# Expert tiles listed by half-shifted jobs, with three buffers for activations, gate columns and row indices

### Which function is being tuned?

```python
D_MODEL, BATCH, SEQ, D_FF, N_EXPERTS, TOP_K = 1024, 8, 2048, 2816, 8, 2

def _swiglu(h, wg, wu, wd):
    return (jax.nn.silu(h @ wg) * (h @ wu)) @ wd

def _moe_swiglu(h, router_w, wg, wu, wd):
    t = h.reshape(b * s, d)
    logits = (t @ router_w).astype(jnp.float32)
    top_v, top_i = lax.top_k(logits, TOP_K)
    w = jax.nn.softmax(top_v, axis=-1)
    gates = jnp.einsum('nk,nke->ne', w, jax.nn.one_hot(top_i, N_EXPERTS, dtype=jnp.float32)).astype(h.dtype)
    out = jnp.zeros_like(t)
    for e in range(N_EXPERTS):
        out = out + gates[:, e:e + 1] * _swiglu(t, wg[e], wu[e], wd[e])
    return out.reshape(b, s, d)

# each layer, for latent tokens and (layer 0) for 256 context tokens:
#   x = x + gate * mixer(adaln(x))        mixer: attention, convolution and Fourier head groups, one projection
#   x = x + gate * channel_mixer(adaln(x)) dense SwiGLU in layer 0, the experts above in layer 1
```

### What does the change do?

A function `jobs()` lists the pairs of tile and chunk, and the engines' programs follow that list. The preparation of the next tile is placed at chunk 1 in place of chunk 4. `hTt`, `gt` and `oi` have three buffers instead of two, and move in SBUF. GpSimd issues a finished tile's add after the gather that follows the next job, in place of ahead of it. Left out below are comments, unchanged lines, and lines in which only the names of loop variables change.

```diff
+def jobs():
+    return [(s - c // 3, c) for s in range(NT + 1) for c in (3, 4, 5, 0, 1, 2) if 0 <= s - c // 3 < NT]
...
 TensorE
-    for jn in range(njob + 1):
-        if jn < njob:
-            t, c = jn // NCH, jn % NCH
+    jl = jobs()
+    for jn in range(njob):
+        t, c = jl[jn]
...
-                    x = mm(ps[:, bg, i * TS:(i + 1) * TS], b_[:, dc * nf + i * 128:dc * nf + (i + 1) * 128], K.hTt[t % 2][:, dc, :], dc == 0, dc == 7)
+                x = mm(ps[:, bg, i * TS:(i + 1) * TS], b_[:, dc * nf + i * 128:dc * nf + (i + 1) * 128], K.hTt[t % 3][:, dc, :], dc == 0, dc == 7)
...
         if jn >= 1:
...
+            down(jn - 1)
-            if c == 4 and t + 1 < NT:
-                prep_h(t + 1)
+        if c == 1 and t + 1 < NT:
+            prep_h(t + 1)
+    down(njob - 1)
...
 ScalarE, prep_h and its place
-            if t >= 2:
-                ac.wait_ge(S["mu"], (t - 2) * NCH + NCH - 1)
-            copy(K.hTt[t % 2][:, half * 4:half * 4 + 4, :],
+            if t >= 3:
+                ac.wait_ge(S["mu"], last_mu[t - 3])
+            copy(K.hTt[t % 3][:, half * 4:half * 4 + 4, :],
...
-        if c == 4 and t + 1 < NT:
+        if c == 1 and t + 1 < NT:
             prep_h(t + 1)
...
 VectorE, prep_h and its place
-        g_, o_ = K.gt[t % 2], K.oi[t % 2]
+        g_, o_ = K.gt[t % 3], K.oi[t % 3]
         ve.wait_ge(S["hld%d" % (t % 2)], t)
-        if t >= 2:
-            ve.wait_ge(S["oadd"], t - 2)
+        if t >= 3:
+            ve.wait_ge(S["oadd"], t - 3)
...
-        if jn < njob and cch == 4 and t + 1 < NT:
-            prep_h(jn // NCH + 1)
+        if jn < njob and cch == 1 and t + 1 < NT:
+            prep_h(t + 1)
...
 GpSimd
-    for jn in range(NT * NCH):
-        t, c = jn // NCH, jn % NCH
+
+    def add_out(t):
+        po.wait_ge(S["yt"], t)
+        po.wait_ge(S["oi"], t)
+        if t >= 1:
+            po.wait_ge(S["oadd"], t - 1)
+        p.indirect_dma_start(K.out_d[:, :], IOA(ap=K.oi[t % 3][:, 0:1], axis=0), K.yt[t % 2][:, 0, :], None, compute_op=ALU.add).then_inc(*S["oadd"].tick(t, by=16))
+
+    full = None
+    for t, c in jobs():
         po.wait_ge(S["md"], t, c)
         gather(t + 1, c)
+        if full is not None:
+            add_out(full)
+            full = None
         if c == NCH - 1:
-            po.wait_ge(S["yt"], t)
-            po.wait_ge(S["oi"], t)
-            if t >= 1:
-                po.wait_ge(S["oadd"], t - 1)
-            p.indirect_dma_start(K.out_d[:, :], IOA(ap=K.oi[t % 2][:, 0:1], axis=0), K.yt[t % 2][:, 0, :], None, compute_op=ALU.add).then_inc(*S["oadd"].tick(t, by=16))
+            full = t
+    add_out(full)
...
 buffers
-    K.gt = [small("gt%d" % i, [128, NS, 4]) for i in range(2)]
-    K.oi = [small("oi%d" % i, [128, NS], I32) for i in range(2)]
+    K.gt = [at(F + 86528 + 32 * i, "gt%d" % i, [128, NS, 4], F32) for i in range(3)]
+    K.oi = [at(F + 86624 + 32 * i, "oi%d" % i, [128, NS], I32) for i in range(3)]
-    K.hTt = [at(F + 16384 + 4096 * i, "hTt%d" % i, [128, 8, TS], BF16) for i in range(2)]
+    K.hTt = [at(F + 16384 + 2048 * i, "hTt%d" % i, [128, 8, TS], BF16) for i in range(3)]
```

### Where does the old version spend its time?

How to read it: one execution, slowest core, us unless ns; L and a number is a source line. 1 busy time by engine, 2 the same in 40 slices (tenths; PEclk the granted TensorE clock), 3 DMA queues, 4 the chain that set the end, 5 groups by cost and what they waited for, 6 DMA issues and landing times.

```text
span 3439.1 us, 67317 instructions; the slowest of 8 cores (3395.0 to 3439.1 us)
## 1 busy us (share of the span) xinstructions
PE 3026.4 (88%) x25821; PEld 1816.6 (53%) x25821; DVE 1321.2 (38%) x2486; ACT 1410.2 (41%) x2021; POOL 535.1 (16%) x547
## 2 busy tenths in 40 slices
PE   4987888888899999887888887399999998999898
PEld 2453333333345554443333333288778877878787
DVE  1667544425543434667444425122122221212121
ACT  2463999994411111554999965011111111111111
POOL 0001010100000000001101104422222222222221
PEclk8998999999999999999999998699999999999999
DMA  9249999995299998726999983614862436263511
GB/s 217 55 93 110 109 108 112 100 109 92 37 147 148 151 147 129 99 65 78 109 108 110 108 132 117 255 30 159 293 209 52 160 94 203 59 221 90 167 29 21
DMA packets 232377, 415.59 MB, mean 121 GB/s; under 512 B 46752, under 2 KB 171424, under 8 KB 223776
## 3 DMA queue, kind: packets, MB, share of 16 engines
q0 software_dynamic: 199536, 343.87, 61.4%
q1 hardware_dynamic: 32528, 67.41, 6.0%
HBM read 1105.17 MB, written 187.20 MB: 376 GB/s over the span
## 4 chain that ended last, share of the span: by engine, by line
PE 64%; ACT 12%; DMA 9%; issue 9%; DVE 4%; SPq 1%; ACTq 0%; DVEq 0%; POOL 0%; POOLq 0%
PE psall L303 64%; ACT pt L878 6%; DMA wb_s<-wsc,wix 6%; DMA xin<-x 2%; ACT rec L878 2%; DVE t L1241 1%; DVE xT L1241 1%; ACT tsq L878 1%; ACT L878 1%; DMA mixd<-og 0%; DVE tmp_0f L1241 0%; SPq L2040 0%; DMA wb_s<-wsc 0%; DMA xin<-ctx 0%; DMA xp<-yd 0%
## 5 line engine op out<-in xcount | busy, mean ns | idle before, releaser
L303 PE MATMUL psall<-hTt,wb_s 128*128 128x128 bf16 x13728 | 819.9, 221 | 47.6 <-DMA wb_s<-wsc,wix 46.6
L303 PEld LDWEIGHTS psall<-hTt,wb_s 128*128 128x128 bf16 x13728 | 798.1, 99 | 98.7 <-issue 57.9
L878 ACT ACTIVATE pt<-psall,rk 128x1024 bf16<-128x1024 f32 (+1 forms) x592 | 621.8, 1091 | 52.7 <-PE psall L303 49.7
L878 ACT ACTIVATE sg<-psall 128x512 f32<-128x512 f32 x234 | 131.5, 562 | 918.9 <-PE psall L303 905.8
L1233 DVE TENSOR_TENSOR aT<-sg,psall 128x512 bf16<-128x512 f32 x234 | 150.4, 643 | 912.3 <-PE psall L303 911.5
L303 PE MATMUL psall<-qf,kf 96*128 96x512 bf16 x1168 | 351.1, 381 | 91.1 <-ACT pt L878 86.9
L303 PE MATMUL psall<-wb_s,aT 128*128 128x512 bf16 x1716 | 408.4, 379 | 0.0
L303 PE MATMUL psall<-hT,wr_s 128*128 128x512 bf16 (+1 forms) x1760 | 356.5, 362 | 10.1 <-ACT hT L878 9.7
L303 PE MATMUL psall<-pt,va 128*128 128x512 bf16 x1168 | 355.6, 382 | 10.1 <-DVE oe L1244 9.4
L1974 POOL DMA_INDIRECT wb_s<-wsc,wix x195 | 194.6, 998 | 754.0 <-PE psall L303 696.7
L303 PEld LDWEIGHTS psall<-hT,wr_s 128*128 128x128 bf16 x1760 | 172.6, 99 | 183.8 <-issue 19.8
(11 more groups left out here) (262 smaller groups left out, 2892.5 us busy)
## 6 DMA issues: line engine op xcount, KB each, us to landing
wsc<-moe_w_gate POOLq DMA_DIRECT2D x40, 1024.0 KB, 34.5
wsc<-moe_w_up POOLq DMA_DIRECT2D x40, 1024.0 KB, 41.9
wsc<-moe_w_down POOLq DMA_DIRECT2D x40, 1024.0 KB, 51.1
wb_s<-wsc SPq DMA_DIRECT2D x5, 3072.0 KB, 14.2
adab<-ada_w POOLq DMA_DIRECT2D x8, 1536.0 KB, 31.2
hs<-zt SPq DMA_DIRECT2D x13, 780.0 KB, 17.9
hld_s<-hs SPq DMA_DIRECT2D x39, 260.0 KB
xin<-x SPq DMA_DIRECT2D x16, 512.0 KB, 15.2
```

The costliest lines, as they stand in the source:

```text
L303: return nc.tensor.matmul(o, lhsT=w, rhs=x, start=start, stop=stop)
L878: return nc.scalar.activation(out=o, in_=x, func=f, scale=scale, bias=bias)
```

### How fast was the old version?

| | |
|---|---|
| median of 3 runs | 3438.78 us (3436.86 to 3444.29) |
| profiled execution's own time | 3440.21 us |
| its span, slowest core (core 1) | 3439.1 us; the cores span 3395.0 to 3439.1 us |
| PE busy | 3026.4 us (88%) |
| DVE, ACT, POOL busy | 1321.2, 1410.2, 535.1 us |
| granted TensorE clock, core 1 | 0.957 of full speed |
| chain that ended last | PE 64%, ACT 12%, DMA 9%, issue 9% |
| 128x128 products on `hTt` | 819.9 us busy, idle before them 47.6 us |
| 128x512 products on `aT` (down) | 408.4 us busy, idle before them 0.0 us |

### What did the forecast say?

TensorE was taken to set the expert stage's time, waiting only for gathered weights. Per switch 2.2 + 0.8 - 0.6 = 2.4 us, at most 17 us over seven, taken as 9 us: 3448 us, range 3435 to 3461.

### Faster or slower?

The kernel now needs 0.87% more time.

The changed kernel took 3467.34 us (median of 8 runs) against 3442.69 us for the kernel before in the same comparison: ratio 1.0087, with a 95% interval of 1.0051 to 1.0122, slower by about 30 us, under 1%. Of the seven runs of the changed kernel that the ratio uses, five took 3458.5 to 3469.8 us and two took 3492.7 and 3495.0 us; by the five alone the loss would be about 21 us. The profiled execution spans 3463.9 us on its slowest core (core 0), 24.8 us more than before.

The account below looks back on a forecast made before the run.

Parts of the forecast that it names:

- the job list is the old one: In the expert stage, chunk 0 of the next tile still follows chunk 5, so no product moves.
- the add pushes the chunks that TensorE waits for: At an expert switch, the add now stands behind chunk 0's gather and ahead of chunk 1, delaying weights; some 2.2 us.
- The add's term: Queue time of the 512 KB add at an expert switch, from chunk 5's expected end 2929.7 to 2931.83: some 2.2 us.
- so I take 9 us: Over seven expert switches at most 17 us; part is absorbed where waits are shorter than in the switch shown, leaving 9 us.
- Preparation, taken as a net 0.2 us for each switch: At each switch the 260 KB sorted-row load costs the stream 0.8 us; transposes filling part of the wait give back 0.6.
- The other side: Add slips into the stream without cost; only transposes and shorter clock recovery count: about 3431 us; faster had chance 0.13.

### Why was the prediction right in its mechanism and wrong in its size?

The main cause of the measured outcome: GpSimd's scattering add of a finished tile, 512 KB, moved from ahead of the next tile's first weight gather to behind it. Where the next tile belongs to another expert, that gather opens a stream of new weights which fills the DMA engines and for which TensorE waits. In the old order the add ran in the empty queue before the stream. In the new order it takes 3 us out of the stream, seven times on each core. With this order alone moved, and nothing else of the change, the kernel took 1.0070 times the time before (1.0032 to 1.0107), 24 us, and where the neighbour core (the other of the pair that slows it when both load weights) streams nothing, the five full chunks took 42.3 us from the first packet to the last instead of 39.0; with it alone put back in the changed kernel, the ratio went from 1.0087 to 1.0022. What is left there, about 8 us, belongs to the rest of the change, the earlier preparation with its new buffers.

- **That the job list is the old one: right.** The products come in the same order, so nothing is shifted by half a tile; a tile without a change of expert takes 29.6 us in both kernels (but for two cores after, with 30.3 us, which were not the slowest), and the down products have 0.0 us of idle time before them in both.
- **That the add pushes the chunks that TensorE waits for: right.** Waits for weights rose from a mean of 30.5 to 47.5 us on a core, and it is in those waits, and behind them, that the time went.
- **The add's term, 2.2 us for each switch: too small.** It was the time from the expected end of chunk 5, half a chunk at 9.35 us for a whole one, to the moment at which the add had landed. That rate came from a stream during most of which the neighbour core streamed too; alone a chunk takes 7.8 us (39.0 us for five), and the last packet of that chunk 5 started at 2927.9 us, not at 2929.7. The add's own packets there start from 2927.3 to 2931.1 us. In the changed kernel three slices of 1 us at 86, 201 and 221 GB/s, where the weights around them move at about 420, show 3 us, and so do the streams with the add alone moved, 42.3 against 39.0 us. With a plain write of the same bytes in the same place the kernel was only 10 us slower than before instead of 30, so much of the price lies in its being an add.
- **That part of the delay is absorbed, "so I take 9 us": this is the step that failed.** The sum had been 2.4 us for each switch and 17 us in all, and was then cut by half because most switches wait less than the one looked at. In fact TensorE waited in every one of the 56 switches, and even the cheapest cost 2.5 us before, so a stream that ends 3 us later went through in full: where the neighbour core streams nothing, a switch cost 6.7 us instead of 3.2. Over all 56 the mean rose from 5.7 to 9.6 us, of which 2.4 us are more waiting and 1.3 us more time in slow jobs: a third wait comes up beside the two, and behind them TensorE's granted clock falls to 0.74, which makes a job of 3.73 us one of 5.36. Most of this slow time takes the place of a wait for the same stream; behind the last wait of a switch, where it is a loss of its own, it is 0.6 us instead of 0.2. Seven times 3.9 us is 27 us, close to the 30 measured.
- **Preparation, taken as a net 0.2 us for each switch (0.8 us for a load of 260 KB that falls into the stream once more, less 0.6 us of transposes that fill a wait): too low.** The rest of the change, with the add in its old place, cost 0.22% (0.01 to 0.44), about 8 us or 1 us for each switch; the traces say 4.4 us for a switch instead of 3.2 where the neighbour core streams nothing. By the traces most of it is the load, which now also runs at the very start of the stream: the first packet came 2.6 us after its gather's issue, and 1.7 us with the load held back to its old start, where a switch cost 5.7 us instead of 6.7. The two times of that kernel, 3470 and 3475 us, do not confirm it.
- **The other side, 3431 us by transposes inside the waits and an easier clock: did not occur.** TensorE waited more often for weights, 23 times on a core instead of 17 on average, and the clock went the other way: 47 of the 56 switches have a job slowed by it, against 21 before.
- **The range, 3435 to 3461 us, was too narrow at the top.** Without the cut to 9 us the same sum gives 3456 us, with 3 us for the add 3461, and with 1.2 us for the preparation besides 3468. So of the 21 us between the 9 forecast and the 30 measured (18 to 42), the cut makes 8, the size of the add 6 and the preparation 7; no term alone explains the miss, and the cut is the largest and had the least reason.

### What carries over to other kernels?

When two DMAs share a queue, ask for each order what the queue has to do at that moment: here a transfer issued into an empty queue was free, and the same transfer issued one instruction later, behind the opening of a stream for which TensorE waits, cost its full 3 us. Price a DMA that adds from a stretch in which a trace shows it holding the queue, and not from its bytes: 3 us here, where 512 KB at the stream's 410 GB/s would be 1.3. And do not discount a delay of the stream's end because waits are short on average: look whether the last wait of even the cheapest case is above zero, and count what the clock loses behind it. Read a stream's rate where no other core shares it: the chunk of 9.35 us on which the forecast built takes 7.8 us alone.

### What did the runs show of the hardware beyond that?

A scattering add of 512 KB (128 rows of 4 KB) landed 7.2 us after its issue, a plain write of the same rows after 4.7 us, and GpSimd's own instruction for it took 1.62 against 1.02 us. Within a stream the add ran at 86 to 221 GB/s. Its 4 KB packets took 0.33 us each on average there, those of the plain write 0.16 us (core 2 of both).

Two cores that stream at the same time slow each other only when they are neighbours. Before the change the 640 packets of a stream took 38.4 to 40.4 us when the other core of the pair (0 and 1, 2 and 3, 4 and 5, 6 and 7) streamed nothing, and 45.2 us on average when it did, up to 49.0.

On cores 6 and 7 of the changed kernel, and on none of the others, TensorE paused in nearly every tile for 0.4 to 0.7 us within a job, without any releaser that the profile shows. The waits of core 7, 2290 us to the end:

```profile
PE psall L308 <- DMA wb_s<-wsc,wix: 32.8, 20, 3.3
PE psall L308 <- issue: 17.8, 32, 0.7
```

Those cores were not the slowest, so it did not set the time. The kernel with the row load held back had such pauses too, on cores 0 to 3, 1.9 to 5.7 us in 4 to 12 times; the other kernels had none. The cause stays open.
